# Out-projection: modulation chunks in batches of four ahead of every second tile

## What was changed

For the first twelve tiles of the out-projection, four modulation chunks are computed ahead of each even tile and none ahead of the odd ones. The stream is laid out to match: product chunks lie at 0, 5, 6 and 11 of each group of twelve, where they lay at 0, 3, 6 and 9. `make_scale2`, which runs at tile 5, names the chunk that ends modulation part 0 by its new place. What is computed is the same.

```diff
-OUT_PLACES = [0, 3, 6, 9]
+OUT_PLACES = [0, 5, 6, 11]
...
         def make_scale2():
 
-            mod_part(0, out_use(OUT_SCALE // 4), OUT_PLACES[OUT_SCALE % 4] + 2)
+            mod_part(0, out_use(OUT_SCALE // 4), OUT_PLACES[OUT_SCALE % 4] - 1)
...
         for n in range(4 * OUT_DENSE):
             c4, use, off, j = out_chunk(n)
-            for i in range(2):
+            for i in range(4 if n % 2 == 0 else 0):
                 k = OUT_PART + 2 * n + i
                 ada_part_chunk(k // KT, use, off + 1 + i, k % KT, k == KT)
             for h in range(2):
                 product_half(c4, use, off, j, h, m_hi, m_lo, mix_wait)
```

## The computation

```python
m = jax.nn.silu(c) @ w_ada + b_ada               # six modulation vectors per sequence
h = rms_norm(x, g_pre) * (1.0 + scale) + shift
q, k, v, u = split(h @ w_in)                      # 2048 -> 4096
attn   = diff_attend(rotary(q), rotary(k), v)     # prompt; and samples over the paged cache
pooled = pool_mix(u)
m = concatenate([rms_norm(attn, g_subln) * (1 - lam_init), pooled]) @ w_out   # 2048 -> 2048
x = x + gate * rms_norm(m, g_post)
h = rms_norm(x, g_pre_ffn) * (1.0 + scale2) + shift2
y = x + gate2 * rms_norm(square(relu(h @ w_ff1)) @ w_ff2, g_post_ffn)
```

## Where the time went without the edit

| | |
|---|---|
| time, median of 3 runs | 1480.02 us (1479.93 to 1483.81) |
| the profiled execution, its own time | 1480.0 us |
| its span in the trace | 1478.3 us |
| TensorE busy | 1438.3 us (97%) |
| VectorE, ScalarE, GpSimd busy | 816.9, 526.7, 120.6 us |
| mean granted TensorE clock, share of full | 0.997 |
| stream read by the queue q1 | 290.49 MB |

### One profiled run, no edit

One profiled execution on the slowest core, in us unless ns is written; L12 is line 12 of the kernel. 1 busy time (PEld: TensorE's weight loads), 2 busy tenths in 40 slices (PEclk: granted clock), 3 DMA queues, 4 the chain that ended last, 5 costly groups with the idle time before them and its releaser, 6 DMA issues.

```text
span 1478.3 us, 26923 instructions
## 1 busy us (share of the span) xinstructions
PE 1438.3 (97%) x10270; PEld 1313.6 (89%) x10270; DVE 816.9 (55%) x1314; ACT 526.7 (36%) x753; POOL 120.6 (8%) x195
## 2 busy tenths in 40 slices
PE   5999999999999989999999999999999999999996
PEld 2777777888688878999998999998999999999996
DVE  4767658857655678665334444334544434455554
ACT  4333334443435644332322333232333232333331
POOL 1000000175310011000000000000000000000002
PEclk9999999999999999999999999999999999999998
DMA  9999989787799878444447444445544444444431
GB/s 359 329 324 332 335 292 331 276 305 278 279 347 342 288 265 294 150 157 148 148 137 255 144 153 160 142 153 200 189 145 168 142 145 145 155 153 142 143 113 72
DMA packets 88459, 319.06 MB, mean 216 GB/s; under 512 B 12240, under 2 KB 12496, under 8 KB 87744
## 3 DMA queue, kind: packets, MB, share of 16 engines
q1 hardware_dynamic: 79776, 290.49, 56.6%
q0 software_dynamic: 5360, 25.14, 4.5%
q10 hardware_dynamic: 3248, 2.39, 0.5%
HBM read 312.18 MB, written 5.80 MB: 215 GB/s over the span
## 4 chain that ended last, share of the span: by engine, by line
PE 90%; DVE 4%; DMA 2%; POOL 1%; ACT 1%; issue 1%; SPq 0%; POOLq 0%; ACTq 0%; DVEq 0%
PE bank L1568 73%; PE bank L1620 8%; PE bank L1530 3%; PE bank L1545 2%; DMA raw<-in_stream 2%; PE bank L1807 1%; POOL pair L1485 1%; DVE w_lo L819 1%; PE bank L1738 1%; DVE pair L1220 0%; ACT h_hi L684 0%; DVE mixed L1208 0%; ACT w_hi L416 0%; PE bank L1837 0%; PE bank L1555 0%
## 5 line engine op out<-in xcount | busy, mean ns | idle before, releaser
L416 ACT ACTIVATE w_hi<-raw 128x1024 fp32r<-128x1024 f32 x352 | 362.4, 1054 | 291.6 <-PE bank L1568 232.8
L819 DVE TENSOR_TENSOR w_lo<-raw,w_hi 128x1024 fp32r<-128x1024 f32 x352 | 420.2, 1226 | 54.3 <-ACT w_hi L416 52.8
L1568 PE MATMUL bank<-m_hi,w_hi 128*128 128x320 f32 x1280 | 397.4, 310 | 0.6 <-issue 0.6
L1568 PE MATMUL bank<-m_hi,w_lo 128*128 128x320 f32 x1280 | 395.5, 309 | 0.0
L1568 PE MATMUL bank<-m_lo,w_hi 128*128 128x320 f32 x1280 | 395.5, 309 | 0.0
L1568 PE MATMUL bank<-h_hi,w_hi 128*128 128x320 f32 x1216 | 379.2, 312 | 0.0
L1568 PE MATMUL bank<-h_hi,w_lo 128*128 128x320 f32 x1216 | 375.7, 309 | 0.0
L1568 PE MATMUL bank<-h_lo,w_hi 128*128 128x320 f32 x1216 | 375.7, 309 | 0.0
L1568 PEld LDWEIGHTS bank<-m_hi,w_hi 128*128 128x128 f32 x1280 | 240.2, 188 | 14.6 <-issue 14.6
L1568 PEld LDWEIGHTS bank<-h_hi,w_hi 128*128 128x128 f32 x1216 | 228.2, 188 | 17.3 <-issue 17.2
L1568 PEld LDWEIGHTS bank<-m_lo,w_hi 128*128 128x128 f32 x1280 | 240.3, 188 | 0.0
(11 more groups left out here) (237 smaller groups left out, 1134.1 us busy)
## 6 DMA issues: line engine op xcount, KB each, us to landing
raw<-in_stream SPq DMA_DIRECT2D x544, 512.0 KB, 5.1
k_pages<-in_kc POOLq DMA_DIRECT2D x16, 512.0 KB, 6.9
v_pages<-in_vc POOLq DMA_DIRECT2D x16, 512.0 KB, 5.1
x<-in_x_cm SPq DMA_DIRECT2D x4, 640.0 KB, 6.8
x_mid<-in_x_cm POOLq DMA_DIRECT2D x1, 2560.0 KB, 10.1
x<-in_x_cm POOLq DMA_DIRECT2D x1, 2560.0 KB, 13.4
v_out<-v_cm POOLq DMA_DIRECT2D x1, 1280.0 KB, 10.0
k_out<-back POOLq DMA_DIRECT2D x1, 1280.0 KB, 6.3
```

Of the source, the lines that this page charges most:

```text
L416: act.activation(w_hi[2 * (j % 2) + h][:, :], raw[slot][:, h * 1024:(h + 1) * 1024], ACT.Copy).then_inc(hi_ready, 1)
L819: dve.tensor_tensor(w_lo[q][:, :], raw[slot][:, h * 1024:(h + 1) * 1024], w_hi[q][:, :], ALU.subtract).then_inc(slot_used[slot], 1)
L1568: last = pe.matmul(bank[j % 2][:, 0:T], w[q][:, k * P:(k + 1) * P], v[:, 8 * h + k, :], start=(h == 0 and k == 0 and n == 0), stop=(h == 1 ...
```

## A guess before measuring

The prediction took TensorE to set the pace, with the weight stream close behind. Six batches fewer at 0.30 us each save 1.8 us, with nothing much added, giving 1478.6 us, range 1476.0 to 1484.0.

## Measured

Slower: a run takes 0.61% more time than it did.

The changed kernel takes 1489.51 us (median of 4 runs, 1486.61 to 1492.79), the kernel before 1479.97 us in the same session (1478.76 to 1483.81): a ratio of 1.0061, 95% interval 1.0043 to 1.0079. It is slower by 0.6%. The profiled execution of the changed kernel took 1486.61 us, its span is 1484.9 us, 6.6 us more than the span before.

What follows compares the result with a forecast made beforehand.

Steps and rivals of the forecast that it cites:

- TensorE sets the pace here, the stream is close behind: Twelve changed tiles: TensorE busy for all of each 9.07 us window, DMA engines loaded to 94 to 101%.
- Six switches between the two kinds of matmul fewer are worth 0.30 us each: Twelve changed tiles: a batch costs about 0.30 us beyond its chunks, so six batches fewer give 1.8 us.
- The gaps of 0.19 and 0.86 us in the weight loads: Weight loads around a modulation batch: 0.19 us of issue ahead, 0.86 us behind, said to agree with 0.30 us.
- The stream would need 353 GB/s, between 345 on average and 369 at best: Weight stream: a pair's six chunks (6.29 MB) in 17.84 us need 353 GB/s, between stage average and best window.
- free ... about 5 us into the tile before; I estimate it lands some 3 us into its batch, about when it is wanted ... nothing much is added.: A batch's fourth chunk: its buffer frees once VectorE splits the raw weights; part of the gain may be lost.
- The scale work at tile five "only finds its sums ready earlier": Scale work at tile five: the change only makes its sums ready earlier; no time was put on it.
- The strongest way to the other side: Late release idles the stream about a microsecond per pair, TensorE waits every batch, about 1485 us; slower given 0.14.

## Afterwards

### Why the prediction was wrong

The main cause of the 9.5 us: the chunks pass through a ring of four buffers, and a batch of four modulation chunks fills all of it. So the batch's fourth chunk can be loaded only once the weights of the even tile behind the batch, which hold that buffer, are split and released. That happens 5.2 to 6.4 us into the odd tile's product of 7.05 us, and from the release to the landing it takes another 5.1 to 6.4 us, so TensorE waits 1.6 to 2.6 us in every batch but the first: 10.6 us in all, against 1.8 us of switches saved. With the even tiles' weights split earlier, so that the release came about 2.4 us into the odd tile (3.9 us in the second pair), and bytes, order of loads and matmuls the same, the kernel took 1483.11 us instead of 1489.51; the kernel before, given the same edit, took 1481.39 us, no faster than without it. That shows the cause for 6.4 of the 9.5 us.

In the first pair (an even tile with its batch and the odd tile behind it), during which the second batch's chunks are loaded, the DMA engines were busy for 99% of the time, and the early release left the second pair at 19.99 us; for that one wait of the five the late release is not shown to be the cause.

Point by point:

- **TensorE sets the pace here, the stream is close behind: the first half is right** for the kernel before, in which one batch of the twelve lost 0.3 us to a load and the others nothing.
- **Six switches between the two kinds of matmul fewer are worth 0.30 us each: right** where it can be seen. The first pair, whose batch waited for no load, took 17.83 us instead of 18.14. The other five pairs could not show it. (The gaps of 0.19 and 0.86 us in the weight loads, which the prediction called in agreement, do not give the 0.30 by themselves.)
- **The stream would need 353 GB/s, between 345 on average and 369 at best: a misreading.** The 345 GB/s was what the kernel drew, not what the engines can give. The first pair of the changed kernel drew 380 GB/s over 17.8 us, a reload of `x` included, and the stream alone drew 414 GB/s from 450.0 to 458.5 us. The busy share, on which the prediction leaned too, does not tell what was left: it read 0.94 at 331 GB/s, 1.01 at 369 and 1.02 at 414. The rate was not what cost in four of the five waits: around each of them the DMA engines stood idle for some 2.5 to 3 us.
- **The step that failed: "free ... about 5 us into the tile before; I estimate it lands some 3 us into its batch, about when it is wanted ... nothing much is added."** The release was put too early by 0.2 to 1.4 us, and release to landing was put at about 5 us, where it took 5.1 to 6.4. The chunk landed 4.1 to 5.1 us into its batch (426.28 - 422.18 to 446.66 - 441.56). It was wanted sooner than the prediction had it: a batch that waits for nothing loads the weights of its last half chunk 2.6 us after its start, so a landing at 3 us is already late, and one at 4.1 to 5.1 us makes 1.6 to 2.6 us of wait. The term put at about nothing so came to 10.6 us in five batches. The estimate was also treated as an event, where it is a loop: in the pair with the scale work product 7.25, evacuation and split 6.44, queue 0.68, load 4.93, the last half chunk 1.07, 20.37 us in all, and the pair could not be shorter than the loop.
- **The scale work at tile five "only finds its sums ready earlier": its place was overlooked.** VectorE does it ahead of splitting tile 6, before and after the change; in the changed kernel that place lies in the loop, so its 0.64 + 0.32 + 0.31 us count once.
- **The strongest way to the other side, an idle stream of about a microsecond in each pair and 1485 us: the right mechanism at too small a size.** The idle stretch was some 2.5 to 3 us in four of the pairs, five pairs lost 1.2 to 2.2 us each against 18.14, and the time was 1489.5 us. It deserved a larger part of the chances, since the time of release could have been read from VectorE's rows of the kernel before. There the split of a tile's weights already ended 5.3 to 6.6 us after the product two tiles ahead of it had ended, at 404.5 and at 431.6 us:

```profile
407.42 2.36 DVE L819 TENSOR_TENSOR w_lo<-raw,w_hi 128x1024 fp32r<-128x1024 f32 x2 [0.46 <-ACT w_hi L416]
...
435.36 2.88 DVE L819 TENSOR_TENSOR w_lo<-raw,w_hi 128x1024 fp32r<-128x1024 f32 x2
```

What stays open: even with the early release the kernel is 3.2 us slower than before, though 1.8 us of switches are saved. In the profiled executions, which are 3.2 us apart as well, 1.9 us lie in the twelve tiles. The second pair of that run still took 19.99 us; a reload of 2.56 MB shared the engines during the first third of the load that it waited for. Two later pairs took 18.7 and 18.4 us, and there the fourth chunk's load still came late, by idle times of 0.78 and 0.47 us in TensorE's weight loads. Whether the stream's rate or the time of one load sets this remainder was not tried.

### What to carry to other kernels

Before operations that feed on a ring of buffers are put together, count how many places the batch spans: a batch as long as the ring needs every buffer emptied ahead of it, and its last load can start only when the last other user lets go. Write that dependency as a loop (work, release, issue, load, use), take each term from rows, and compare its sum with the period; a loop that comes out within a microsecond of the period is not slack. With three chunks ahead of each even tile and one ahead of each odd one, a demand nearly as uneven, the kernel took 1480.99 us, no longer than before, so the span of the batch counted and not the unevenness; a fall in the DMA share beside a longer time is the sign to look for.

### What the runs showed of the hardware that was not expected

One core's transfers ran faster than its average of 345 GB/s let one think: 380 to 388 GB/s over a whole first pair of 17.8 to 18.1 us, a reload of `x` beside the stream included, and for the stream alone 414 GB/s from 450.0 to 458.5 us. The Trainium skill, page "DMA: Bandwidth & Descriptors", section "Where 436 GB/s comes from", names about 358 GB/s per core as what binds transfers from HBM to SBUF. These rows lie above it, and the measurement decides; the same page, under "Measured (HBM→SBUF, 128 partitions, SWDGE, issued from GpSimd)", calls about 358 GB/s what each core gets when both cores of a pair stream, and this kernel runs on one core.

A chunk of 1 MB, loaded as two halves into a ring with little else queued, landed 4.5 to 5.8 us after its last issue, where its bytes at 400 GB/s would take 2.6 us. The Trainium skill's page "DMA: Bandwidth & Descriptors", section "Anatomy of one DMA — SWDGE (gpsimd) path", puts a fixed cost of about 2.0 us on a transfer, measured on another issuing path; with 1.05 MB at its 436 GB/s that gives 4.4 us as an estimate from the page. The traces show 0.1 to 1.4 us more.
